# Semaphores cleared by ranges, a selection that settles four bits a round, and four moves in the order of loads and matmuls

**Profiler page.** The page is one execution under the profiler, slowest core; times in us unless marked ns, Lnnn a source line. Parts: engine busy times, 40 slices in busy tenths (PEclk is TensorE's granted clock), DMA queues, the critical chain, the costliest instruction groups (busy, mean ns, idle before and its releaser), DMA issues. The chain is left out here.

```text
span 4807.7 us, 48514 instructions
## 1 busy us (share of the span) xinstructions
PE 3604.7 (75%) x15687; PEld 2231.4 (46%) x15688; DVE 1754.6 (36%) x3910; ACT 907.7 (19%) x1691; POOL 629.5 (13%) x829
## 2 busy tenths in 40 slices
PE   5998467786139999399969999154888954499994
PEld 2343345563024444144458887143667741244442
DVE  3000588962641111500056664424444422411113
ACT  1000222221010000200033331013343410200001
POOL 0000522223000000100021111023211110000001
PEclk8999577788569999699979988575899977599997
DMA  6663211003157962411220000131010023675563
GB/s 231 233 205 137 93 41 51 35 25 93 52 214 273 321 221 82 163 65 67 87 74 32 16 32 1 43 102 52 19 36 19 15 89 108 254 254 201 188 216 134
DMA packets 229082, 549.38 MB, mean 114 GB/s; under 512 B 31185, under 2 KB 88361, under 8 KB 221964
## 3 DMA queue, kind: packets, MB, share of 16 engines
q1 hardware_dynamic: 200416, 460.45, 27.8%
q0 software_dynamic: 16768, 52.57, 3.2%
q10 hardware_dynamic: 11696, 33.81, 1.9%
HBM read 465.42 MB, written 93.45 MB: 116 GB/s over the span
## 5 line engine op out<-in xcount | busy, mean ns | idle before, releaser
L822 PE MATMUL z_ps<-w_cols,featT 128*128 128x438 f32 (+1 forms) x1664 | 635.8, 539 | 3.6 <-PEq L114 3.6
L822 PEld LDWEIGHTS z_ps<-w_cols,featT 128*128 128x128 f32 x1664 | 313.2, 191 | 330.4 <-issue 330.4
L2538 PE MATMUL g_ps<-wg,xT 128*128 x736 | 328.5, 600 | 1.7 <-ACT xT L2567 0.8
L2555 PE MATMUL y_ps<-wd,hT 128*128 x736 | 326.8, 597 | 1.3
L2538 PE MATMUL u_ps<-wu,xT 128*128 x736 | 323.4, 592 | 0.0
L849 DVE COPY z_cols<-z_ps 128x438 f32<-128x438 f32 (+1 forms) x52 | 32.1, 618 | 658.4 <-PE z_ps L822 546.3
L2595 DVE TENSOR_TENSOR hid<-sg,u_ps 128x512 f32<-128x512 f32 x46 | 31.6, 688 | 609.1 <-PE u_ps L2538 609.1
L1155 ACT ACTIVATE lg<-lg,nmax 128x128 f32<-128x128 f32 (+7 forms) x192 | 143.6, 748 | 570.1 <-DVE nmax L1140 549.6
L993 PE MATMUL side_ps<-x,featT 128*128 128x256 f32 x896 | 240.2, 428 | 0.0
L1140 DVE CUSTOM_DVE_ANT_0 lg<-lg_ps,biased 128x128 f32<-128x128 f32 (+7 forms) x192 | 139.0, 725 | 256.1 <-PE lg_ps L1114 217.6
L2538 PEld LDWEIGHTS g_ps<-wg,xT 128*128 128x128 f32 x736 | 141.5, 193 | 180.6 <-issue 180.6
(11 more groups left out here) (745 smaller groups left out, 5686.1 us busy)
## 6 DMA issues: line engine op xcount, KB each, us to landing
wg<-in_w_expert_gate SPq DMA_DIRECT2D x32, 2048.0 KB, 8.2
wu<-in_w_expert_up SPq DMA_DIRECT2D x32, 2048.0 KB, 9.5
wd<-in_w_expert_down SPq DMA_DIRECT2D x32, 2048.0 KB, 9.8
w_ada_later<-in_w_ada SPq DMA_DIRECT2D x40, 1024.0 KB, 5.3
y_slots<-y_rows ACTq DMA_DIRECT2D x46, 512.0 KB, 8.0
cx<-z_even SPq DMA_DIRECT2D x24, 512.0 KB
w_cols<-in_o_w_in SPq DMA_DIRECT2D x12, 886.0 KB, 6.8
z_odd<-z_cols SPq DMA_DIRECT2D x48, 221.5 KB
```

The costliest lines, as they stand in the source:

```text
L822: last = pe.matmul(acc[q % 4][:, 0:n], featT[:, k, m * P:(m + 1) * P], w[i % 2][:, k, 0:n], start=(k == 0), stop=(k == KC - 1))
L2538: last = pe.matmul(ps[:, :], xT[:, j, :], wt[:, ring, j, :].rearrange("p one f -> p (one f)"), start=(j == 0), stop=(j == KC - 1))
L2555: last = pe.matmul(y_ps[:, cols], hT[:, f, :], X.down[:, ring, f, cols] .rearrange("p one f -> p (one f)"), start=(f == 0), stop=(f == FC ...
```

**Timings so far.**

| what | value |
|---|---|
| time, median of 3 (lowest to highest) | 4805.67 us (4796.9 to 4806.1) |
| the profiled execution: own time, span | 4809.34 us, 4807.7 us |
| mean granted TensorE clock | 0.843 of full speed |
| PE busy | 3604.7 us (75%) |
| DVE busy | 1754.6 us (36%) |
| ACT busy | 907.7 us (19%) |
| POOL busy | 629.5 us (13%) |
| DMA | 549.38 MB, mean 114 GB/s |

**Reference program.**

```python
for l in range(DEPTH):
    mp = ada_mod(c_prompt, w_ada[l], b_ada[l]); ms = ada_mod(c_sample, w_ada[l], b_ada[l])
    hp = modulate(xp, g_norm_mix[l], mp[0], mp[1]); hs = modulate(xs, g_norm_mix[l], ms[0], ms[1])
    ...                                   # mixer of the layer, ends in concat([...]) @ w_out[l]
    xp = xp + mp[2] * op
    xs = xs + ms[2] * osm
    xp = xp + mp[5] * moe_ffn(modulate(xp, g_norm_ffn[l], mp[3], mp[4]), *ex)
    xs = xs + ms[5] * moe_ffn(modulate(xs, g_norm_ffn[l], ms[3], ms[4]), *ex)
# sample rows of layer 0: score = sum over index heads of relu(q_idx . k_idx) * w_idx,
# keys outside its TOPK best (top_k: ties go to the lower index) are masked with NEG
```

**Change tried.** It has six parts. Semaphores with adjoining numbers are cleared by one instruction on their range. The selection of the sample rows copies each row's scores to 16 partitions; each partition tries its own value of the next four bits, a matmul with a block matrix adds up how many of the 16 hold, and 8 rounds replace 31. The two halves of `w_out` for the sample rows are loaded by GpSimd behind its other work instead of by ScalarE at the stage's start, and the products and additions that use them move one tile back. In the two preparation stages the last tile's quarters stand ahead of the transposes (in layer 1 the first two of them ahead of the transposes, and the other two ahead of the gated keys' work), their row load comes earlier, and layer 0 waits for their store one stage later. In the first projection the first units' weights are loaded ahead of the two copies of 4 MB that fill unused slots.

```diff
@@ clear_signals
-    for s in sems:
-        nc.gpsimd.sem_clear(s)
+    nums = sorted(s.num for s in sems)
+    while nums:
+        n = 1
+        while n < len(nums) and nums[n] == nums[0] + n:
+            n += 1
+        nc.gpsimd.sem_clear(range(nums[0], nums[0] + n))
+        nums = nums[n:]
     nc.all_engine_barrier()
...
@@ stage_modulate
-                if sample is not None:
-                    sample.S.gpsimd(pool)
                 pool.memset(ss[:, :, :], 1.0).then_inc(ss_filled, 1)
                 if router is not None:
                     router.gpsimd(pool, G)
+                if sample is not None:
+                    sample.S.gpsimd(pool)
+                    sample.load(pool, G, layer)
...
             @block.scalar
             def _(act):
-                if sample is not None:
-                    sample.load(act, G, layer)
                 act.wait_ge(ss_filled, 1)
...
-                    if sample is not None and t in (4, 5):
-                        sample.S.copy_parts(act, t - 4, 512)
-                    if sample is not None and t == 6:
+                    if sample is not None and t in (5, 6):
+                        sample.S.copy_parts(act, t - 5, 512)
+                    if sample is not None and t == 7:
...
                     sample.S.prepare(dve, G, G["smp_feat"])
+                    one(6)
                     sample.add(dve, step, 0)
-                    one(6)
+                    one(7)
                     sample.add(dve, step, 1)
                     root_inputs(3)
-                    one(7)
                     inverse(3)
...
+                    if sample is not None and t in (5, 6):
+                        sample.fold(pe, t - 5)
                     if sample is not None and t in (4, 5):
-                        sample.fold(pe, t - 4)
-                    if sample is not None and t in (3, 4):
-                        sample.sum(pe, t - 3)
...
@@ stage_project, SyncE
-                filling = finite_slots(sp, G, slots_filled) if fill else 0
                 if later:
                     for u in range(ADA_RING):
                         A.load(sp, G, u)
+                filling = finite_slots(sp, G, slots_filled) if fill else 0
...
@@ stage_even_prompt, SyncE
-                X.wait_stored(sp, TILES - 2)
+                X.load(sp, TILES - 1)
...
@@ FourBits (new)
+    COPIES = P // NB
+    SHIFTS = (27, 23, 19, 15, 11, 7, 3, 0)
+    ROUNDS = len(SHIFTS)
...
+    def begin(self, dve, step, sem, base):
+        self.base = base
+        for r, shift in enumerate(self.SHIFTS):
+            low = self.COPIES - 1 if shift else 7
+            step(dve.tensor_scalar(self.own[:, r:r + 1], self.place[:, :], low, shift, ALU.bitwise_and,
+                                   ALU.logical_shift_left), sem)
+        step(dve.memset(self.base[:, :], 0), sem)
+        step(dve.tensor_tensor(self.guess[:, :], self.base[:, :], self.own[:, 0:1].bitcast(U32), ALU.bitwise_or), sem)
+
+    def advance(self, dve, step, sem, r, places):
+        shift = self.SHIFTS[r]
+        each = 1.0 if shift else 0.5
+        step(dve.tensor_scalar(self.step[:, :], places[:, :], each, -1.0, ALU.mult, ALU.add), sem)
+        step(dve.scalar_tensor_tensor(self.base[:, :], self.step[:, :], shift, self.base[:, :], ALU.logical_shift_left,
+                                      ALU.bitwise_or), sem)
+        if r + 1 < self.ROUNDS:
+            step(dve.tensor_tensor(self.guess[:, :], self.base[:, :], self.own[:, r + 1:r + 2].bitcast(U32), ALU.bitwise_or), sem)
...
@@ stage_even_sample, preparation
-                    X.store(sp, 0)
+                    X.store(sp, TILES - 1)
                     sp.wait_ge(stored, 80)
-                    X.wait_stored(sp, 0)
...
-                    for j in range(2):
-                        X.sum(pe, x_ps[j][:, 0:X.WIDE], 0, j).then_inc(x_summed, 1)
+                    for j in range(X.PARTS):
+                        X.sum(pe, x_ps[j][:, 0:X.WIDE], TILES - 1, j).then_inc(x_summed, 1)
                     pe.wait_ge(kn_ready, 1)
                     for g in range(5):
                         pe.transpose(t_ps[:, g, :], qn[:, g, :, :].rearrange("p a d -> p (a d)"), ident[0:NB, 0:NB])
                     for g in range(5):
                         last = pe.transpose(i_ps[:, g, :], zs[:, E_QI + g * HD:E_QI + (g + 1) * HD], ident[0:NB, 0:NB])
                     last.then_inc(transposed, 1)
-                    for j in range(2, X.PARTS):
...
@@ stage_even_sample, selection
+            rows4 = tile_of(nc, c2, "s_rel_rows", [P, IDXH, W])
+            rel = rows4[0:NB, :, :]
+            score = tile_of(nc, c2, "s_score", [P, W])
+            wi = tile_of(nc, c2, "s_wi", [NB, IDXH])
...
+                    dve.wait_ge(wi_loaded, 16)
+                    step(dve.tensor_scalar(wi[:, :], wi[:, :], (IDXH * HD) ** -0.5, None, ALU.mult), scored)
                     dve.wait_ge(rel_loaded, 16)
-                    step(dve.tensor_scalar(score[:, :], rel[:, 0, :], wi[:, 0:1], None, ALU.mult), scored)
+                    own = score[0:NB, :]
+                    step(dve.tensor_scalar(own, rel[:, 0, :], wi[:, 0:1], None, ALU.mult), scored)
                     for i in range(1, IDXH):
-                        step(dve.scalar_tensor_tensor(score[:, :], rel[:, i, :], wi[:, i:i + 1], score[:, :],
-                                                      ALU.mult, ALU.add), scored)
-                    top.begin(dve, step, picked, score[:, :], PAST + 1)
-                    for b in top.BITS:
-                        top.round(dve, step, picked, b, PAST + 1)
-                    top.finish(dve, step, picked, score[:, :], PAST + 1)
+                        step(dve.scalar_tensor_tensor(own, rel[:, i, :], wi[:, i:i + 1], own, ALU.mult, ALU.add), scored)
+                    dve.wait_ge(copies_made, 1)
+                    copies = s_ps[:, :, :].rearrange("p a n -> p (a n)")[:, 0:W]
+                    top.begin(dve, step, picked, copies, W)
+                    F.begin(dve, step, picked, top.guess[1])
+                    for r in range(F.ROUNDS):
+                        step(dve.tensor_scalar(top.flag[:, :], top.sign[:, :], F.guess[:, :].bitcast(F32), 0.0, ALU.is_ge,
+                                               ALU.add, accum_out=top.count[:, :]), picked)
+                        step(dve.tensor_scalar(F.enough[:, :], top.count[:, :], top.need[:, :], None, ALU.is_ge), enough_made)
+                        dve.wait_ge(places_summed, r + 1)
+                        F.advance(dve, step, picked, r, n_ps[r % 2])
+                    top.finish(dve, step, picked, copies, W)
...
+                    pe.wait_ge(scored, 1 + IDXH)
+                    for i, (a, e) in enumerate(spans):
+                        last = pe.matmul(s_ps[:, i, 0:e - a], F.copy[:, :, :].rearrange("p b j -> p (b j)"), score[0:NB, a:e],
+                                         start=True, stop=True)
+                    last.then_inc(copies_made, 1)
+                    for r in range(F.ROUNDS):
+                        pe.wait_ge(enough_made, r + 1)
+                        pe.matmul(n_ps[r % 2][:, :], F.same[:, :, :].rearrange("p b j -> p (b j)"), F.enough[:, :],
+                                  start=True, stop=True).then_inc(places_summed, 1)
                     pe.wait_ge(mask_made, 1)
                     for i, (a, e) in enumerate(spans):
-                        last = pe.matmul(m_ps[:, i, 0:e - a], expand[:, :], score[:, a:e], start=True, stop=True)
+                        last = pe.matmul(m_ps[:, i, 0:e - a], F.first[:, :, :].rearrange("p b h -> p (b h)"), score[:, a:e],
+                                         start=True, stop=True)
                     last.then_inc(spread, 1)
...
@@ stage_nsa_sample, preparation
+                    X.load(sp, 0)
...
+                    for j in range(2):
+                        X.sum(pe, x_ps[j % 2][:, 0:X.WIDE], 0, j).then_inc(x_summed, 1)
...
-                    for j in range(2):
+                    for j in range(2, X.PARTS):
+                        pe.wait_ge(X.ready, j - 1)
                         X.sum(pe, x_ps[j % 2][:, 0:X.WIDE], 0, j).then_inc(x_summed, 1)
...
-                    for j in range(2, X.PARTS):
-                        pe.wait_ge(X.ready, j - 1)
-                        X.sum(pe, x_ps[j % 2][:, 0:X.WIDE], 0, j).then_inc(x_summed, 1)
```

More of the change, by code:

```diff
@@ L651, in _ @@
                         router.sum_parts(pe, featT, t - 1, P)
+                    if sample is not None and t in (5, 6):
+                        sample.fold(pe, t - 5)
                     if sample is not None and t in (4, 5):
-                        sample.fold(pe, t - 4)
-                    if sample is not None and t in (3, 4):
-                        sample.sum(pe, t - 3)
+                        sample.sum(pe, t - 4)
                 if router is not None:
@@ L660, in _ @@
                     router.fold_parts(pe, TILES, NB)
```

(72 more changed lines are left out.)

31 lines of the change are left out of this document (11 added, 20 removed).

**Effect.** New time over old: 0.9833, so faster.

The changed kernel takes 4725.36 us (median of 4 runs, 4722.31 to 4726.36) against 4805.89 us before (4796.9 to 4808.05): a ratio of 0.9833 with a 95% interval of 0.9821 to 0.9845, 80.5 us less. The profiled execution took 4724.38 us with a span of 4722.8 us, 84.9 us less than the span before; the mean granted clock is 0.848 (0.843 before). Of the four runs of a kernel further down, the one with two moves undone, three took 4750 us and one took 5056 us at a lower granted clock (0.764 against 0.845 to 0.847); its ratio leaves that one out.

A forecast was written before the change was run, and what follows sets the result against it. Stages run one after another between all-engine barriers, so savings on a stage's last chain come off the end. Terms of -37, -26, -7 and -8, -8 and -8 us sum to -94 us, to 4712 us, range 4685 to 4740.

The forecast's parts named there:

- Clears: Stage ends: some 530 of GpSimd's 617 clears, 0.07 us each while everyone waits at the barrier, go; -37 us.
- Selection: Sample-row selection: eight four-bit rounds of 2.7 us replace 31 passes of 53.6 us, plus score copies and tables; net -26 us.
- Last tile's quarters: Both preparation stages: quarters put ahead fill time in which TensorE waits; -7 us in layer 0, -8 us in layer 1.
- Early units: First projection: TensorE's 9.9 us wait for its first unit shrinks; -8 us.
- `w_out` on GpSimd: Modulation stages: VectorE's 8.5 us row wait halves, last tiles stop waiting for the sample rows' product; -4 us each, -8 us.
- some of the sum may come back: Whole kernel: the next stage may wait for a DMA, or TensorE's clock be granted lower after shorter rests; no size given.

The follow-up runs named there:

- the one with two moves undone: Changed kernel with slot-filling copies again ahead of the first units' weights and the last tile's quarters (with layer 0's store wait) put back: 4750.19 us, ratio 0.9889.
- the eight kernels: The kernel before (4805.89 us), the changed kernel (4725.36 us) and the six experiment kernels, 4715.23 to 4769.61 us.

**Why the prediction was right, and where a step failed.**

The kernel became 80.5 us faster (4805.89 to 4725.36 us, ratio 0.9833), where 94 us were forecast, to 4712 us, with 4685 to 4740 as the range. The main cause is the time that all engines spent at the 40 stage ends while GpSimd cleared 617 semaphores one by one: these ends sum to 50.7 us before and to 15.8 us after, and with the ranges put alone into the kernel before they sum to 15.5 us while the rest of the program stays at 4757 us. The second is the selection, 23.0 us, and the third the last tile's quarters, 21.4 us in two stages.

- **Clears, -37 us forecast, -34.9 us measured.** The step was that some 530 of 617 clears at 0.07 us each would go. 526 went, and with the ranges put alone into the kernel before nothing of what they gave was lost in the rest of the stages. Right.
- **Selection, -26 us forecast, -23.0 us measured.** The step was that 31 rounds give way to eight of 2.7 us, plus the copying of the scores and the tables. A round took 2.87 us, which is 1 us more in all. The matmuls that copy the scores took 4.0 us (3.8 forecast) and the table of bits 1.8 us (about 2). Two terms were left out. VectorE now reads the copies from PSUM in two passes that took 0.74 and 0.75 us from SBUF and take 1.29 us each, 1.1 us together. And the stage now loads the head weights itself, behind the score rows: the first pass over the scores starts 4.7 us into the stage instead of 4.1. With the 31 rounds put back alone the stage's body was 79.2 us against 55.6.
- **Last tile's quarters, -15 us forecast, -21.4 us measured** (11.4 in layer 0 and 10.1 in layer 1). The quarters are the four parts of the last tile's product with `w_out`. The reasoning, that put ahead they fill time in which TensorE waits, was right: VectorE's idle time ahead of the next stage fell from 12.7 and 13.2 us to 0.7 and 1.4 us. What was mis-sized is the term: the forecast set 7 and 8 us where the idle time, less the clears, was 10.8 and 10.7 us (1.9 and 2.6 us of the 12.7 and 13.2 were the stage ends), and the quarters ahead hold up the transposes of layer 0 by 1 us only. With the quarters put back (and layer 0's wait for their store with them), the bodies were 31.4 and 55.0 us, as long as before. In layer 0 the parts work together: the quarters can start with the stage only because their rows are loaded in the stage before (they waited for them until 6.4 us into it), and about 2 us come from waiting for the store in a later stage; these shares are estimates, no run took them apart.
- **Early units, -8 us forecast, -12.8 us measured.** A unit is one of the 40 pieces of layer 1's modulation. TensorE's wait of 9.9 us for the weights of the first one went as a whole, and with it the slow stretch behind it: after the wait TensorE was granted 0.71 of its clock over 10 us, which by itself is nearly 3 us of lost work (an estimate), and the same eight matmuls of a unit took 1.93 us, without the wait 1.06 us. The forecast even took off 2 us where it had to add 3. With the copies of 4 MB put ahead again, the only edit in this stage, it was 12.0 us longer.
- **`w_out` on GpSimd, -8 us forecast, +5.2 us measured in the trace (+3.1 and +2.1).** This is the step that failed, with both its halves. First, VectorE's wait of 8.5 us for the modulation rows was to halve once the loads of `w_out` stood behind GpSimd's work: it went to 7.5 us. In the eight kernels the rows came 7.8 to 10.2 us into the stage where ScalarE issued `w_out` ahead of them, and 6.8 to 7.5 us where GpSimd did, so about 1 to 3 us is what `w_out` cost them. With the `w_out` loads held back until all of the rows had landed, they still came 6.85 us into the stage, against 6.98 us: most of the wait was never for `w_out`. What `w_out` did delay in the changed kernel were the router's 64 KB, issued last: the first product with them started 20.8 us into the stage instead of 18.1 in layer 0, 20.2 instead of 18.6 in layer 1, and 16.8 us with the loads held back (in one stage of layer 1, with the selection undone, it started at 17.0 us without any wait, so the delay isn't there every time). The Trainium skill ("DMA: Bandwidth & Descriptors", Issuing engines are not separate DMA queues) says that transfers started by ScalarE, SyncE or GpSimd run on the same 16 DMA engines and interleave. The trace agrees, as moving 4 MB from one queue to another gave 1 us to the rows and took 2.7 us from the router's weights in layer 0. Second, the last tiles were no longer to wait for the sample rows' product: tiles 6 and 7 don't, but the sample tile does. Its squares start 56.2 us into the stage of layer 0 instead of 49.6, and it is turned (transposed by TensorE) at 60.8 instead of 57.9 us; it is the last in the chain either way, so the wait was handed on to the tile that sets the end.
- How much of the 5.2 us the move itself costs isn't settled. TensorE's 270 matmuls of such a stage took 31.9 and 31.8 us in the changed kernel and 30.8 and 30.0 us before, so some 3 of the 5.2 us go with slower matmuls, and the move isn't shown to cause these: with it undone as a whole they took 31.7 and 31.5 us and the stages 65.8 and 67.3 us. The same stage, with the same instructions, took 67.2 to 68.4 us where the first product with `w_out` ran at half clock (3.6 us) and 62.7 to 63.7 us where it ran at full clock (1.9 us), in kernels that differ elsewhere. The kernel with the move undone took 4715.23 us (ratio 0.9825, 0.9808 to 0.9841, against 0.9833, 0.9821 to 0.9845). What stands is that the forecast gain of 8 us isn't there.
- The forecast said that some of the sum may come back through DMA waits or a lower clock. The 34 other bodies grew by 2.1 us in sum, and the mean clock rose from 0.843 to 0.848: nothing that counts came back. That the clock would be granted lower after shorter rests didn't show; where a rest of 9.9 us was taken away, at the first unit, the clock of the next 10 us went from 0.71 to 1.00.

The total came out near the forecast because errors met, which is luck: 13 us too much for `w_out`, 5 for clears and selection and 2 in the other stages, against 11 us too little for quarters and units, which makes the 84.9 us by which the spans of the two profiled executions differ. The medians differ by 80.5 us.

**What to carry to other kernels.**

Where a program is a row of stages with a barrier each, price the barrier's whole end once, from the first bookkeeping instruction to the release, and multiply: 0.9 us at each of 40 ends was worth more here than any of the five changes inside a stage. Where a stage's length moves by a few us, compare the busy time of TensorE over the same matmuls first: here stages of the same code lay 4 to 6 us apart with it. Idle time of the main engine while it waits for a load is worth its own length and then some, as the matmuls behind it run slower for a while. Moving work back by one tile can't be counted as a gain while the tile that ends the stage needs it; follow the chain from the stage's end, not from the tile that waits most.

**What the runs showed of the hardware that was not expected.**

- A clear of a range takes little longer than the clear of one semaphore: 44 ns at the median (37 to 50) for each of 617 single ones, 65 ns (44 to 178) for the 82 ranges that cover the same 617, and 47 ns for the 91 of the changed kernel.
- Sixteen identical matmuls (128x32 by 128x512) took 1.90 us or 3.64 us in the same place of the same stage, from kernel to kernel and from layer to layer, at granted clocks of 1.00 and 0.50, and stages with the same instructions lay 4 to 6 us apart with TensorE's busy time over 270 matmuls (31.9 and 31.8 us against 28.1 and 27.1 us). Changes elsewhere in the program went along with the flip: what flips it isn't shown.
- A pass of VectorE that scales 1,025 float32 columns takes 0.74 us on 8 partitions from SBUF and 1.29 us on 128 partitions from PSUM, while the counting pass takes 1.27 and 1.28 us on 8 and on 128 partitions, both from SBUF, and the pass that makes the mask 0.68 and 0.70 us, from SBUF too: the place of the input made the difference here, not the number of partitions.
